# Projecting the gates of a hybrid encoder layer inside differential attention, in eight blocks, with the sigmoid split into exp and a reciprocal

## The chip, the core and the metric

One core of a Trainium2 chip runs the whole kernel. The metric is the device time of one execution in microseconds (us); the kernel before took 1996.61 us as the median of three runs (1993.59 to 2000.27).

## What is computed

One layer of a bidirectional encoder on 512 tokens of width 1024, in float32. The first half of the layer matters here:

```python
h = rms_norm(x, g_mix[l])
z = h @ w_in[l]
z_qa, z_ka, z_va, z_cq, z_ckv, z_kr, z_g = jnp.split(z, IN_OFFSETS, axis=-1)
...
o_a = diff_attention(q_a, k_a, v_a, lam, lam_init, g_subln[l])       # 8 heads, two softmax maps each
o_b = mla_attention(z_cq, z_ckv, z_kr, positions, g_q[l], g_kv[l], w_uq[l], w_ukv[l])   # 8 heads
gates = jax.nn.sigmoid(z_g + b_gates[l]).reshape(b, s, 2, d)
merged = gates[:, :, 0] * (o_a @ w_o_diff[l]) + gates[:, :, 1] * (o_b @ w_o_mla[l])
x = x + merged @ w_out[l]
x = x + moe_ffn(rms_norm(x, g_ffn[l]), ...)                          # top 4 of 32 experts
```

The gates `z_g` are 2048 of the columns of `z`. They are wanted only in `merged`, after both attentions.

## The kernel before, in words

Every float32 product is made of three matmuls, with each operand split into a high part that the fast format holds exactly and the rest: high times high, high times low, low times high. ScalarE makes the high part (`act_split` for weights, a copy), VectorE the low one (`dve_split`, a subtraction). Weights come in chunks of 128 x 2048 elements (1 MB) into four buffers `raw`, and are split into two pairs `whi`/`wlo`.

The stages are written out by hand, one instruction stream for each engine, joined by semaphores:

- The projection runs over groups of 512 columns (`groups_of_projection`, L75; `pe_group`, L445). A group with all 1024 rows is two chunks and 96 matmuls of 512 columns. Its order is: four groups of q and k of differential attention ("rope_da"), two of its values, three of the latents of MLA, four of the gates, and then, from `LATE` on, nine shorter groups or half groups that multiply the normalised, transposed latents `cT_hi`/`cT_lo`. Groups alternate between two sets of four PSUM banks. ScalarE takes a gate group with four `Sigmoid` activations (L2002), and GpSimd stores it to `gT_scratch` in HBM. Ahead of `LATE`, TensorE transposes the latents (L2203) once ScalarE has given a bank set free.
- Differential attention (`one_da` on each engine: L730, L821, L952, L624) runs over 8 heads, each of 4 units of 128 queries. A unit is scores (`pe_scores`, L658, 12 matmuls that go in pairs on half the rows of the array), the row maximum (`dve_top`, L877), two exponentials (`act_exp`, L785), the reciprocal of the sums (L886), a scaled copy (`act_term`, L896), the difference of the two maps (`dve_combine`, L909), its transposition (`pe_turn`, L681, banks 4 and 5 in turn), the high and low copies of it (`act_map` L797, `dve_map` L929). Each half head then gets its product with the values (`pe_values`, L697 to L699, 24 matmuls of 256 columns in a head, bank 6). `pe_squares` (L706) sums the squares of a head into bank 7. The work of a head is spread over its own and the next head's units. `heads_loop` (L525) writes out the first two and the last two heads and loops over those between.
- `sp_attention` (L536) loads q, k and v of the next head into `q_raw`, `k_raw`, `v_raw`, which lie where `hT_hi` (the normalised input, high part) lay, and which MLA uses too. `act_qk` and `pool_qk` split them; POOL is GpSimd.
- MLA (`one_mla`) is laid out in the same way, with 2 units of 2 query tiles a head.
- The output stage (`sp_output` L1032, `pe_output` L1053, `dve_output` L1124): four groups of two chunks (MLA's and differential attention's output weights, two halves of 512 rows each), then the product with `w_out`, first half (`pe_out_front`, 96 matmuls) and then tile by tile (`pe_out_tile`). VectorE splits the two chunks of the next group (L429), multiplies the group's banks with the gates (L1147, L1153), adds (L1155), and after two groups splits the merged rows (L1160). The gates are loaded into one buffer `gstage` (L1042), the next after the last use.
- The mixture of experts takes the rest of the time, from about 780 us on.

## Time and profile before

| | us |
|---|---|
| median of three runs | 1996.61 |
| the profiled execution, its own time | 1999.97 |
| the profiled execution, its span | 1998.1 |
| projection, up to its last matmul | 0 to 427 |
| differential attention, up to MLA's first scores | 427 to 545 |
| MLA | 545 to 664 |
| output stage, up to the tiles of `w_out` | 666 to 775 |
| the rest (routing, experts, final norm) | 775 to 1998 |

Times inside the kernel are counted from the start of the span. A row of the timeline gives the start of an instruction, its duration, its engine and line, what it writes and reads, and in square brackets how long the engine had been idle before it and whose end released it. TensorE's matmuls are pipelined and their recorded durations overlap, so its work is read as the distance from one start to the next. PEclk is the granted clock of TensorE as a share of 2.4 GHz.

### The profile page before, as it was taken

To read this page: it belongs to the slowest core of one execution; us is meant where nothing else is said; L and a number is where in the kernel's file an instruction comes from. 1 tells how busy PE (TensorE), PEld (TensorE's weight loads), DVE (VectorE), ACT (ScalarE), POOL (GpSimd) and SP (SyncE) were. 2 spreads that over 40 slices of the span, in tenths; PEclk is the share of its full clock that TensorE was granted. 3 is DMA by queue.
4 is the path that set the end of the run, shared out by engine and by line. 5 is a ranking of instruction groups with operands and counts; after the bars stand their busy time and mean duration, and the time that the engine had idled before them with its cause. 6 is when DMAs were issued, how large, how long until landed. Compare 5 with 4: busy or idle time off the path is not lost.

```text
span 1998.1 us, 25763 instructions
## 1 busy us (share of the span) xinstructions
PE 1862.7 (93%) x8871; PEld 1537.4 (77%) x8871; DVE 1444.1 (72%) x1121; ACT 1196.0 (60%) x1046; POOL 259.3 (13%) x253
## 2 busy tenths in 40 slices
PE   5999998988887999789999999999999999999993
PEld 4888886766676788668888888888888888888882
DVE  4221312338878644779999999999999999999992
ACT  3332423348855322457777777777777776777772
POOL 0000000012244100421121111101001010100101
PEclk9999998988888999789999999999999999999997
DMA  5333343631222344479999999999999999999993
GB/s 194 127 127 131 106 147 75 204 132 53 69 63 69 142 174 175 160 274 401 389 392 385 395 387 391 390 385 387 381 389 374 392 380 382 384 379 388 375 357 116
DMA packets 184418, 530.67 MB, mean 266 GB/s; under 512 B 21761, under 2 KB 45860, under 8 KB 184374
## 3 DMA queue, kind: packets, MB, share of 16 engines
q1 hardware_dynamic: 169494, 485.13, 64.3%
q0 software_dynamic: 14880, 44.95, 8.1%
q8 instruction: 29, 0.48, 0.1%
q14 instruction: 15, 0.12, 0.0%
HBM read 495.84 MB, written 42.63 MB: 269 GB/s over the span
## 4 chain that ended last, share of the span: by engine, by line
PE 53%; DMA 1%; ACT 1%; issue 1%; DVE 1%; POOL 0%; POOLq 0%; ACTq 0%; DVEq 0%
PE ps L1838 33%; PE ps L1841 17%; PE ps L1824 1%; PE ps L1816 1%; DMA raw<-in_w_down 1%; PE ps L1863 0%; ACT mwhi L1367 0%; DMA y_scratch<-ye,sidx 0%; ACT whi L1367 0%; DVE x L1631 0%; DMA x<-y_scratch 0%; DMA lists<-table_scratch 0%; ACT ye L1392 0%; DVE mwlo L1528 0%; POOL stat L1736 0%
## 5 line engine op out<-in xcount | busy, mean ns | idle before, releaser
L1528 DVE TENSOR_TENSOR wlo<-raw,whi 128x2048 fp32r<-128x2048 f32 x128 | 293.1, 2290 | 23.5 <-ACT whi L1367 22.9
L1528 DVE TENSOR_TENSOR mwlo<-mraw,mwhi 128x2048 fp32r<-128x2048 f32 x128 | 290.2, 2288 | 26.9 <-ACT mwhi L1367 25.0
L429 DVE TENSOR_TENSOR wlo<-raw,whi 128x2048 fp32r<-128x2048 f32 (+2 forms) x46 | 100.5, 2187 | 276.9 <-ACT whi L423 276.4
L1528 DVE TENSOR_TENSOR mwlo<-raw,mwhi 128x2048 fp32r<-128x2048 f32 x128 | 287.3, 2286 | 8.1 <-ACT mwhi L1367 6.3
L1367 ACT ACTIVATE mwhi<-mraw 128x2048 fp32r<-128x2048 f32 x128 | 242.9, 1913 | 80.2 <-DMA mraw<-in_w_down 39.4
L1367 ACT ACTIVATE whi<-raw 128x2048 fp32r<-128x2048 f32 x128 | 245.4, 1918 | 53.2 <-DMA raw<-in_w_down 27.7
L1367 ACT ACTIVATE mwhi<-raw 128x2048 fp32r<-128x2048 f32 x128 | 242.5, 1914 | 20.3 <-PE ps L1841 6.5
L1838 PE MATMUL ps<-mwhi,xT_hi 128*128 128x512 f32 x760 | 239.1, 396 | 7.6 <-DVE mwlo L1528 7.4
L423 ACT ACTIVATE whi<-raw 128x2048 fp32r<-128x2048 f32 (+2 forms) x46 | 84.1, 1833 | 260.2 <-PE ps L470 147.0
L1838 PE MATMUL ps<-mwlo,xT_hi 128*128 128x512 f32 x760 | 235.2, 391 | 0.0
L1841 PE MATMUL ps<-mwhi,xT_lo 128*128 128x512 f32 x760 | 235.2, 391 | 0.0
L1838 PEld LDWEIGHTS ps<-mwhi,xT_hi 128*128 128x128 f32 x760 | 140.9, 189 | 42.7 <-DVE mwlo L1528 12.4
L1838 PEld LDWEIGHTS ps<-mwlo,xT_hi 128*128 128x128 f32 x760 | 143.4, 189 | 30.4
L1841 PEld LDWEIGHTS ps<-mwhi,xT_lo 128*128 128x128 f32 x760 | 143.2, 188 | 30.2
L468 PE MATMUL ps<-whi,hT_hi 128*128 128x512 f32 (+1 forms) x288 | 110.7, 384 | 3.2 <-DVEq L2105 3.2
L470 PE MATMUL ps<-whi,hT_lo 128*128 128x512 f32 (+1 forms) x288 | 110.2, 383 | 0.0
L469 PE MATMUL ps<-wlo,hT_hi 128*128 128x512 f32 (+1 forms) x288 | 110.1, 382 | 0.0
L1379 ACT ACTIVATE xT_hi<-ps 128x1024 fp32r<-128x1024 f32 x33 | 33.8, 1023 | 98.2 <-PE ps L1816 98.1
L877 DVE TENSOR_REDUCE soft<-ps 128x2 f32<-128x1024 f32 x48 | 58.7, 1222 | 40.0 <-PE ps L658 23.4
L1838 PE MATMUL ps<-mwhi,aT_hi 128*128 128x512 f32 x264 | 84.3, 400 | 2.5 <-DVE aT_lo L1586 2.5
L1706 POOL COPY gidx<-lists 128x4 int32 x31 | 16.5, 531 | 517.3 <-PE ps L1816 494.1
L1838 PE MATMUL ps<-whi,xT_hi 128*128 128x512 f32 x264 | 82.3, 393 | 0.0
(316 smaller groups left out, 3771.2 us busy)
## 6 DMA issues: line engine op xcount, KB each, us to landing
raw<-in_w_up SPq DMA_DIRECT2D x126, 1024.0 KB, 9.4
raw<-in_w_gate SPq DMA_DIRECT2D x66, 1024.0 KB, 11.6
mraw<-in_w_down SPq DMA_DIRECT2D x64, 1024.0 KB, 12.4
raw<-in_w_down SPq DMA_DIRECT2D x64, 1024.0 KB, 11.9
mraw<-in_w_gate SPq DMA_DIRECT2D x62, 1024.0 KB, 11.0
raw<-in_w_in SPq DMA_DIRECT2D x24, 1024.0 KB, 5.3
raw<-in_w_uq SPq DMA_DIRECT2D x18, 256.0 KB, 3.7
qkT_scratch<-ostage POOLq DMA_DIRECT2D x4, 1024.0 KB, 8.7
```

Of the source, the lines that this page charges most:

```text
L423: nc.scalar.activation(pair_of(n)[0][:, 0:per * w], raw[n % RAW][:, 0:per * w], ACT.Copy).then_inc(hi_done, 1)
L429: nc.vector.tensor_tensor(pair_of(n)[1][:, 0:per * w], raw[n % RAW][:, 0:per * w], pair_of(n)[0][:, 0:per * w].bitcast(F32), ALU.subtract) ...
L468: nc.tensor.matmul(o, ah, wh[:, kk, :], start=first, stop=False)
L469: nc.tensor.matmul(o, ah, wl[:, kk, :], start=False, stop=False)
L470: mm = nc.tensor.matmul(o, al, wh[:, kk, :], start=False, stop=last)
L877: nc.vector.tensor_reduce(s[:, 0:2], ps[:, 2 * (u % 2):2 * (u % 2) + 2, :], AX_X, ALU.max).then_inc(kd.topped, 1)
L1367: nc.scalar.activation(mwhi[slot_of(g, c, MSPL)][:], mraw[slot_of(g, c, MRAW)][:], ACT.Copy).then_inc(m_hi_done, 1)
L1379: nc.scalar.activation(xT_hi[:].rearrange("p k t -> p (k t)"), ps[:, 6:8, :].rearrange("p b n -> p (b n)"), ACT.Copy).then_inc(x_hi, 1)
L1528: nc.vector.tensor_tensor(mwlo[s][:], mraw[r][:], mwhi[s][:].bitcast(F32), ALU.subtract).then_inc(m_lo_done, 1)
L1816: mm = nc.tensor.transpose(ps[:, 6 + k // 4, (k % 4) * P:(k % 4 + 1) * P], xe[:, k * P:(k + 1) * P], ident[:])
L1838: nc.tensor.matmul(ps[:, bank + n, :], hi[:, k, :], w[s][:, kk * D + 512 * n:kk * D + 512 * n + 512], start=first and w is mwhi, stop=False)
L1841: mm = nc.tensor.matmul(ps[:, bank + n, :], lo[:, k, :], mwhi[s][:, kk * D + 512 * n:kk * D + 512 * n + 512], start=False, stop=last)
```

## The change

- The gates leave the projection's list. The latents' three groups come first, then q and k, then the values, then the groups from `LATE` on.
- A new list of eight gate groups, one to a head, each a single chunk of all 1024 rows by 256 columns. In `pe_attention` a head's 48 gate matmuls (24 for each of two blocks of 128 columns, into banks 5 and 7) stand in four parts of 12 between its units of scores and what follows them; in head 0, 24 stand ahead of the first scores and 24 between the units.
- ScalarE takes each block with `Exp` of the negated sum (two activations of 128 x 512 a head) into `gout`, and GpSimd stores it. VectorE adds 1 and takes the reciprocal of the four loaded 128 x 2048 buffers in the output stage.
- ScalarE and VectorE split one gate chunk in each of heads 0 to 6 (the first ahead of attention).
- Bank 5 and 7 are taken by the gates: differential attention now transposes into bank 4 alone, and its squares go to bank 4 too, four columns a head, copied out by VectorE (`dve_squares`) one head later. `pe_turn` waits for all earlier low copies, and `pe_squares` for the low copy of the head's second transposition.
- The normalised input must stay until the last gate matmul. Differential attention's q, k and v get buffers of their own, over the latents' `cT`, so their first splits and the first load of v wait for the end of the projection; MLA's first load waits for the last gate chunk to be used (`chunk_used, PCH`).
- The loop over differential heads is written out on every engine. The bias columns of the gates are negated once. MLA's rotary key is staged in a buffer of its own.

The diff, cut to its core:

```diff
 def groups_of_projection():
 
     g = []
+    for c in range(0, C_W, 512):
+        g.append(dict(w="w_in", col=C_COL + c, kt=KD, src="h", kind="latent", row=c, n=min(512, C_W - c)))
     for n in range(2 * QK_W // 512):
         g.append(dict(w="w_in", col=512 * n, kt=KD, src="h", kind="rope_da", dst="qkT", row=512 * n, n=512))
     for n in range(QK_W // 512):
         g.append(dict(w="w_in", col=2 * QK_W + 512 * n, kt=KD, src="h", kind="rows", dst="va", row=512 * n, n=512))
-    for c in range(0, C_W, 512):
-        g.append(dict(w="w_in", col=C_COL + c, kt=KD, src="h", kind="latent", row=c, n=min(512, C_W - c)))
-    for n in range(2 * D // 512):
-        g.append(dict(w="w_in", col=G_COL + 512 * n, kt=KD, src="h", kind="gate", dst="gT", row=512 * n, n=512))
...
+def groups_of_gates():
+
+    return [dict(w="w_in", col=G_COL + 2 * P * n, kt=KD, src="h", kind="gate", row=2 * P * n, n=2 * P) for n in range(HEADS)]
...
-        per = 4 if g["kt"] % 4 == 0 else 3
+        per = KD if g["kind"] == "gate" else 4 if g["kt"] % 4 == 0 else 3
...
+                if kd is da:
+                    sp.wait_ge(chunk_used, GCH)
+                sp.dma_start(kd.v_raw[:], values[0]).then_inc(kd.v_in, 16)
+
+            if kd is da:
+                sp.wait_ge(c_lo, NCT + 1)
                 for s in range(2):
                     sp.wait_ge(stored[s], 16 * 3)
                 first_head()
+                for h in range(1, HEADS):
+                    sp.wait_ge(da.hi, da.loads * h)
+                    sp.wait_ge(da.lo, da.loads * h)
+                    for dst, src in qk_of(h):
+                        sp.dma_start(dst, src).then_inc(da.qk_in, 16)
+                    sp.wait_ge(da.v_lo, h)
+                    sp.dma_start(dav_raw[:], values[h]).then_inc(da.v_in, 16)
+                    sp_chunk(sp, GCH + RAW + h - 1)
+                sp_chunk(sp, GCH + RAW + HEADS - 1)
                 return
-            if kd is ml:
-                for s in range(2):
-                    sp.wait_ge(stored[s], 16 * ((len(STORES) - s + 1) // 2))
-                sp.wait_ge(da.hi, 2 * HEADS)
-                sp.wait_ge(da.lo, 2 * HEADS)
-                first_head()
+            for s in range(2):
+                sp.wait_ge(stored[s], 16 * ((len(STORES) - s + 1) // 2))
+            sp.wait_ge(chunk_used, PCH)
+            first_head()
...
+            def store_gate(f):
+                pool.wait_ge(gate_out, f + 1)
+                pool.dma_start(gT_d[f * P:(f + 1) * P, :], gout[f % 2][:]).then_inc(gate_stored[f % 2], 16)
+
             def one_da(h, p, first):
+                if h:
+                    store_gate(2 * h - 1)
                 pool_v(pool, da, h, p)
                 kd, n = next_qk(h, da)
-                pool_qk(pool, kd, n, 1 - p)
+                if kd is da:
+                    pool_qk(pool, kd, n, 1 - p)
+                store_gate(2 * h)
+                if kd is not da:
+                    pool_qk(pool, kd, n, 1 - p)
 
             def one_mla(h, p, first):
                 if isinstance(h, int) and h == 1:
@@ -636,7 +676,9 @@
                     pool_qk(pool, ml, n, 1 - p)
                 pool_v(pool, ml, h, p)
 
-            heads_loop(pool, one_da)
+            for h in range(HEADS):
+                one_da(h, h % 2, h == 0)
+            store_gate(2 * HEADS - 1)
...
+            if kd is da:
+                if T:
+                    pe.wait_ge(da.map_lo, T)
+                if t == 2 and h >= 1:
+                    pe.wait_ge(sq_taken, h)
+            elif first and t == 0:
+                pe.wait_ge(da.map_lo, NT * HEADS)
+                pe.wait_ge(sq_taken, HEADS - 1)
+            elif first and t == 1:
+                pe.wait_ge(gate_out, 2 * HEADS - 1)
+            else:
+                pe.wait_ge(ml.map_lo, T - 1)
+                if is1(h + 1) and t == 2:
+                    pe.wait_ge(sq_taken, HEADS)
             for k in range(NT):
...
+            if h < HEADS - 1:
+                pe.wait_ge(da.map_lo, NT * (h + 1) + 2)
+            else:
+                pe.wait_ge(ml.map_lo, 1)
             for t in range(NT):
-                mm = nc.tensor.matmul(ps[:, 7, bass.ds(NT * h + t, 1)], osq[:, t * P:(t + 1) * P], onec[:, 0:1],
-                                      start=True, stop=True)
+                mm = nc.tensor.matmul(ps[:, 4, t:t + 1], osq[:, t * P:(t + 1) * P], onec[:, 0:1], start=True, stop=True)
...
+            def gate(h, i, k0):
+
+                n = GCH + h
+                if k0 == 0:
+                    pe.wait_ge(lo_done, n + 1)
+                    if h:
+                        pe.wait_ge(gate_out, 2 * h + i - 1)
+                wh, wl = [b[:].rearrange("p (k c) -> p k c", k=KD) for b in pair_of(n)]
+                o = ps[:, 5 + 2 * i, :]
+                for k in (k0, k0 + 1):
+                    w_h, w_l = wh[:, k, i * P:(i + 1) * P], wl[:, k, i * P:(i + 1) * P]
+                    nc.tensor.matmul(o, w_h, hT_hi[:, k, :], start=k == 0, stop=False)
+                    nc.tensor.matmul(o, w_h, hT_lo[:, k, :], start=False, stop=False)
+                    mm = nc.tensor.matmul(o, w_l, hT_hi[:, k, :], start=False, stop=k == KD - 1)
+                if k0 == KD - 2:
+                    mm.then_inc(gate_made if i == 0 else chunk_used, 1)
+
             def one_da(h, p, first):
+                def gates(u):
+                    if first:
+                        gate(h, 1, 2 * u)
+                    else:
+                        gate(h, u // 2, 4 * (u % 2))
+                        gate(h, u // 2, 4 * (u % 2) + 2)
+
+                if first:
+                    for k in range(0, KD, 2):
+                        gate(h, 0, k)
                 pe_scores(pe, da, h, p, 0, first)
+                gates(0)
                 if not first:
                     pe_turn(pe, da, h - 1, 2, False)
                     pe_values(pe, da, h - 1, 1 - p, 0, is1(h))
                 pe_scores(pe, da, h, p, 1, first)
+                gates(1)
                 if not first:
                     pe_turn(pe, da, h - 1, 3, False)
                 pe_scores(pe, da, h, p, 2, first)
+                gates(2)
                 pe_turn(pe, da, h, 0, first)
                 if not first:
                     pe_values(pe, da, h - 1, 1 - p, 1, is1(h))
                 pe_scores(pe, da, h, p, 3, first)
+                gates(3)
...
+            def open_gate(f):
+                if f % 2:
+                    act.wait_ge(chunk_used, GCH + f // 2 + 1)
+                else:
+                    act.wait_ge(gate_made, f // 2 + 1)
+                if f >= 2:
+                    act.wait_ge(gate_stored[f % 2], 16 * (f // 2))
+                nc.scalar.activation(gout[f % 2][:], ps[:, 5 + 2 * (f % 2), :], ACT.Exp,
+                                     bias=cols[:, BG + f:BG + f + 1], scale=-1.0).then_inc(gate_out, 1)
+
             def one_da(h, p, first):
                 if not first:
                     act_term(act, h - 1, 3, False)
                     act_map(act, da, h - 1, 2, is1(h))
+                    open_gate(2 * h - 1)
+                act_exp(act, da, h, 0, first)
+                act_v(act, da, h, p)
+                if h < HEADS - 1:
+                    act_split(act, GCH + h + 1)
...
                     act_take(act, da, h - 1, is1(h))
+                    open_gate(2 * h)
...
                     act_map(act, da, last, 2, False)
                     act_exp(act, ml, h, 0, first)
                     act_map(act, da, last, 3, False)
+                    open_gate(2 * HEADS - 1)
...
+        def dve_squares(dve, h):
+
+            dve.wait_ge(squared, h + 1)
+            nc.vector.tensor_copy(msr[:, NT * h:NT * (h + 1)], ps[:, 4, 0:NT]).then_inc(sq_taken, 1)
+
         def dve_attention(dve, link):
             def one_da(h, p, first):
                 if not first:
                     dve_inverse(dve, h - 1, 3)
                 dve_top(dve, da, h, 0)
+                if h >= 2:
+                    dve_squares(dve, h - 2)
                 if not first:
                     dve_map(dve, da, h - 1, 2)
                     dve_combine(dve, da, h - 1, 3, False)
                 dve_inverse(dve, h, 0)
                 dve_top(dve, da, h, 1)
+                if h < HEADS - 1:
+                    dve_split(dve, GCH + h + 1)
...
+                dve.wait_ge(gate_in, 16 * (n + 1))
+                link(nc.vector.tensor_scalar(gstage[:], gstage[:], 1.0, None, ALU.add))
+                link(nc.vector.reciprocal(gstage[:], gstage[:]))
                 wait_group(dve, j - 1)
                 if g["kind"] == "merge_b":
-                    dve.wait_ge(gate_in, 16 * (n + 1))
                     if n:
                         dve.wait_ge(m_lo, 1)
                     link(nc.vector.tensor_tensor(mtmp[:], bank_set(s), gstage[:], ALU.mult))
...
-                elif g["kind"] == "gate":
-                    wait_stage(act, j)
-                    for f in range(4):
-                        c = BG + g["row"] // P + f
-                        ins = nc.scalar.activation(ostage[store_no[j] % 2][:, f, :], ps[:, 4 * s + f, :], ACT.Sigmoid,
-                                                   bias=cols[:, c:c + 1])
-                        link(ins)
-                    nc.scalar.sem_inc(stage_full, 1)
-                    nc.scalar.sem_inc(set_free[s], 1)
...
                 if j == NPG:
+                    act_split(act, GCH)
+                    act.wait_ge(chunk_used, GCH)
                     act_qk(act, da, 0, 0, None, 0)
...
```

## Rows read from the trace of the kernel before

**Rows 1.** Busy time of each engine in stretches: projection, three attention heads, output stage
```profile
core 0: us, PE busy (x) PEld busy (x) DVE busy (x) ACT busy (x) POOL busy (x), PEclk, DMA share, GB/s
250.00:300.00 50.00, 50.00 (x222) 41.42 (x221) 9.17 (x4) 14.41 (x15) 2.29 (x3) 1.00 0.46 148
...
457.84:501.62 43.78, 35.99 (x217) 27.61 (x216) 36.68 (x72) 38.32 (x89) 11.43 (x9) 0.84 0.18 56
...
690.30:753.70 63.40, 63.40 (x281) 52.50 (x280) 27.05 (x12) 13.23 (x8) 0.00 (x0) 1.00 0.43 152
```
**Rows 2.** Timeline of ScalarE in the projection: the sigmoids of two successive gate groups
```profile
269.02 2.83 ACT L2002 ACTIVATE ostage<-ps,cols 128x512 f32<-128x512 f32 x4
...
290.79 2.83 ACT L2002 ACTIVATE ostage<-ps,cols 128x512 f32<-128x512 f32 x4
```
**Rows 3.** Timeline of TensorE: the latents' transposition, after the last gate group
```profile
313.77 6.22 PE L2203 MATMUL ps<-ident,cbuf 128*128 128x128 f32 x40 [3.15 <-ACTq L2006]
```
**Rows 4.** Timeline of TensorE in one head of differential attention
```profile
492.13 0.50 PE L658 MATMUL ps<-khi,qhi 64*128 64x512 f32 x2
...
493.03 0.66 PE L681 MATMUL ps<-ident,amap 128*128 128x128 f32 x4
493.62 0.50 PE L658 MATMUL ps<-khi,qhi 64*128 64x512 f32 x2
...
496.29 0.36 PE L697 MATMUL ps<-aT_hi,vhi 128*128 128x256 f32 x1
...
497.89 0.50 PE L658 MATMUL ps<-khi,qhi 64*128 64x512 f32 x2
...
500.64 1.05 PE L706 MATMUL ps<-onec,osq 128*128 128x1 f32 x8 [0.21 <-ACT osq L806]
...
501.62 0.50 PE L658 MATMUL ps<-khi,qhi 64*128 64x512 f32 x2
```
**Rows 5.** Timeline of ScalarE and VectorE: the two copies of one transposition
```profile
489.87 0.60 ACT L797 ACTIVATE aT_hi<-ps 128x512 fp32r<-128x512 f32 x1 [0.18 <-PE ps L681]
...
490.50 0.69 DVE L929 TENSOR_TENSOR aT_lo<-ps,aT_hi 128x512 fp32r<-128x512 f32 x1 [0.27 <-ACT aT_hi L797]
```
**Rows 6.** Timeline of all engines where differential attention starts
```profile
428.94 0.50 PE L658 MATMUL ps<-khi,qhi 64*128 64x512 f32 x2 [2.13 <-issue]
...
431.49 1.28 ACT L785 ACT_TABLE_LOAD   x1 [2.77 <-DVE soft L879]
433.75 0.69 ACT L785 ACTIVATE probs<-ps,soft 128x512 f32<-128x512 f32 x1 [0.97 <-DMA vb_scratch<-ostage]
```
**Rows 7.** Groups of ScalarE's instructions: the split of a weight chunk
```profile
L423 ACT ACTIVATE whi<-raw 128x2048 fp32r<-128x2048 f32 x38 | 72.7, 1915 | 212.9 <-PE ps L470 130.2 <-PE ps L477 82.1 <-ACT ostage L2009 0.5
```
**Rows 8.** DMA issues by line (count, KB each, median us to landing): gates, MLA's rotary part
```profile
gstage<-gT_scratch SPq DMA_DIRECT2D x4, 1024.0 KB, 5.6
...
r_raw<-qrT_scratch SPq DMA_DIRECT2D x16, 128.0 KB, 3.7
```
**Rows 9.** Timeline of GpSimd and TensorE: one low part for MLA's first head, its first scores
```profile
538.45 1.30 POOL L617 TENSOR_TENSOR qlo<-q_raw,qhi 128x512 fp32r<-128x512 f32 x1 [2.37 <-ACT qhi L593]
...
545.03 0.77 PE L665 MATMUL ps<-khi,qhi 128*128 128x512 f32 x1
```
**Rows 10.** Timeline of VectorE in the output stage, and TensorE's first tile of `w_out`
```profile
690.49 2.29 DVE L429 TENSOR_TENSOR wlo<-raw,whi 128x2048 fp32r<-128x2048 f32 x1 [8.58 <-ACT whi L423]
...
721.33 2.29 DVE L1160 TENSOR_TENSOR mT_lo<-mtmp,mT_hi 128x2048 fp32r<-128x2048 f32 x1 [2.14 <-ACT mT_hi L1111]
...
762.84 4.49 DVE L429 TENSOR_TENSOR wlo<-raw,whi 128x2048 fp32r<-128x2048 f32 x2
...
775.32 0.39 PE L1072 MATMUL ps<-whi,mT_hi 128*128 128x512 f32 x1
```
**Rows 11.** Single lines of VectorE: ns smallest/median/largest, first and last start, form
```profile
L886 DVE RECIPROCAL soft<-soft x32: 151/166/167, 435.2 to 545.9; 128x2 f32<-128x2 f32 x32
...
L1508 DVE RECIPROCAL stat<-stat x1: 178/178/178, 820.5 to 820.5; 128x4 f32<-128x4 f32 x1
...
L2095 DVE TENSOR_SCALAR xrows<-xrows,stat x4: 748/749/754, 17.3 to 19.3; 128x1024 f32<-128x1024 f32 x4
```

115 lines of the change are left out of this document (67 added, 48 removed).

## The prediction, made before the changed kernel was run

> **What bounds the kernel now.** I read the kernel by stages: first busy time and granted clock in stretches, then TensorE's timeline in each, then what VectorE does where TensorE might come to wait for it. In the projection and in the output stage TensorE is busy without a gap at full clock (2.4 GHz), and VectorE and ScalarE have far more than half of the time free [rows 1]. Two successive gate groups are taken 21.77 us apart, which is 96 matmuls at 0.227 us [rows 2]. Differential attention is another matter. Three heads take 43.78 us, 14.6 us each, of which ScalarE is busy 12.8 and VectorE 12.2, and TensorE stands at a mean clock of 0.84, so part of the time at 1.2 GHz [rows 1]. There the chain score, maximum, exponential, map, transposition bounds, and TensorE has holes. The change takes work from a stage where every microsecond of TensorE counts and puts it into those holes. So the question is how large the holes are, and what the work brings with it.
>
> **The projection.** Four gate groups go: 4 x 21.77 = 87.1 us [rows 2]. The latents' groups are the same matmuls in another place. Their norm (four scalings for each of two parts, on ScalarE and VectorE) has groups of 21.8 us to hide behind as before, since it now runs under the q and k groups; if it did not fit, TensorE would wait at the transposition, where the trace has 3.15 us of waiting for ScalarE's four sigmoids [rows 3]. One copy of the values' group replaces those, about 1 us shorter: -1.0. Sum of the stage: **-88.1 us**.
>
> **A head of differential attention.** TensorE's own work at full clock, from start to start: a unit of scores 0.90 (492.13 to 493.03), a transposition 0.59 (to 493.62), the values of half a head 1.60 (496.29 to 497.89), the squares 0.98 (500.64 to 501.62) [rows 4]. Four units, four transpositions, two halves and the squares are 3.6 + 2.4 + 3.2 + 1.0 = 10.1 us. So the holes are 14.6 - 10.1 = 4.5 us a head, 36 us in all: less than half of the 87 us that are to go there. The gates add 48 x 0.227 = 10.9 us a head, and the program becomes 21.0 us. ScalarE gets one chunk split of 1.9 us [rows 7] and two activations of 0.7 [rows 6]: 12.8 + 3.3 = 16.1 us. VectorE gets a split of 2.2 [rows 10] and a small copy: 14.6 us. **TensorE becomes the bound of a head.**
>
> Three edits add a wait. The squares share bank 4 with the transpositions and wait until the one issued just before them is copied twice. A copy pair takes 0.18 + 0.60 + 0.69 us after the transposition's end [rows 5], 1.5 us, in which nothing else stands in TensorE's program: the next head's scores are queued behind it. The single bank for transpositions costs nothing else, since 2.7 us of gate matmuls or 1.6 us of values stand between two of them. The third is the order on VectorE. ScalarE copies a transposition until 5.0 us into the head, then come the gate (0.6), two exponentials (1.4), v (0.5) and the split (1.9): 9.4. VectorE then splits (2.3), makes a low copy (0.65) and a map (0.75): 13.1 us, for a transposition that TensorE wants at 13.6. It just fits; I put 0.2 us on it. A head: 21.0 + 1.5 + 0.2 = **22.7 us**. Heads 1 to 6: 136.2 us.
>
> What hides ScalarE's and VectorE's extra work is TensorE's longer program. POOL's two extra stores a head are released late and nobody waits for them but the block after next. SP's chunk loads stand behind the loads of q, k and v, a head early.
>
> **Head 0.** Before, scores start 2.3 us after the last matmul of the projection (426.7 to 428.94) [rows 6]. Now the two high copies of q and k wait for that matmul, ahead of the copy that frees the banks: +1.3. Then come 24 gate matmuls, 5.4 us, before the first scores, which end at 9.9. The maximum, the exponentials, v, the chunk split, the gate's exponential and the scaled copy follow one another on ScalarE, up to 16.7 us; TensorE's transposition can start at 18.6, after VectorE has split the chunk, and the next head follows the second transposition at **22.6 us**. One part is saved: the table load of 1.28 us ahead of the first exponential [rows 6], since no sigmoid has come between; it is not in my 22.6. The Trainium skill ("ScalarE: Activation LUTs", section "What ACT_TABLE_LOAD costs") puts a change of set at about 2.66 us with its drain; by that the head would be 1.4 us better than before in this point.
>
> **Head 7, and MLA's first load.** ScalarE's stream has the split of MLA's q and k in the middle of head 7, behind the second exponential. Before, they were loaded a head ahead. Now the load waits for the last gate matmul, 19.4 us into the head, and the four transfers are queued and landed (3.7 us for the last, issued over some 1.5) [rows 8] at about 24.5. Behind this wait on ScalarE stand the scaled copy, the map and two exponentials, and TensorE waits for their transposition. Then POOL: it splits MLA's operands only after storing a gate block that ScalarE makes late, at 30.2 us. Three subtractions of 1.3 us [rows 9] end at 35.1, and MLA's first scores start there. **35.1 us** instead of 22.7. MLA's first head has one more exponential: +0.7.
>
> Sum: from the projection's last matmul to MLA's first scores 22.6 + 136.2 + 35.1 = 193.9, and 1.5 more for slow-clock stretches behind the two large holes (2.6 and 9.5 us); before it was 545.03 - 426.7 = 118.3 [rows 6, 9]. **+77.1 us**, with MLA's 0.7 **+77.8**.
>
> **The output stage.** Here VectorE had to spare, and gets four additions and four reciprocals of 128 x 2048. An addition is like the scaling of 1024 elements in 0.75 us, so 1.4 [rows 11]. A reciprocal of that size isn't in the trace. With 2 elements it takes 166 ns, with 4 it takes 178 [rows 11]: 6.0 ns for each more, 12.4 us for 2048. The ends are 2.3 us, if it goes like a two-input operation [rows 10], and 27.8 us, by the 151 ns of the smallest of the first row (13.5 ns an element). I take 12.4, the slope of the medians. 
> VectorE's chain from 690.49 to the split that releases the first tile of `w_out`: eight splits of 2.2, eight multiplications, additions and low copies of 2.25, two waits of 2.14 for ScalarE [rows 10], makes 39.9; with the gates' load of 5.6 us behind each last use [rows 8] 1.8 us stick out; with four times (1.4 + 12.4 + 0.3 for two links) = 56.4 the sum is 98.1. It ends at 788.6, and the tile started at 775.32 [rows 10]. **+13.3 us**. TensorE waits in between, but that lies within. The point from which it costs anything is a reciprocal of about 9 us, and beyond it each microsecond costs four. The experts' first weights are then loaded later, with over 20 us of cover.
>
> **Sum.** -88.1 + 77.8 + 13.3 = +3.0 us. The profiled execution took 1999.97, so 2003; it was 3.4 us above the median of the runs, 1996.61, which becomes 1999.6. **Forecast 2000 us**: the gain in the projection is given back twice, in heads that TensorE now bounds and at the reciprocals.
>
> **Rivals.** *A, the reciprocal is cheap.* If it runs near one element a cycle (2.3 us), the output stage costs nothing: 1999.6 - 13.3 = 1986 us, faster. For it: my slope rests on 12 ns between two kinds of very short instructions. Against it: a cheap reciprocal would show 2 ns there. *B, the reciprocal is dearer, and VectorE bounds the output stage outright.* It decides from 9 us on; at 8.5 ns an element, between my slope and the steep one, it takes 17.5 us and the stage 13.3 + 4 x 5.1 = 33.7: 2020 us, slower. *C, TensorE's clock stays at 0.84 in attention* [rows 1]: 21.0/0.84 is 25.0 us a head, +4.0 for seven heads: 2028 us. Against it: the share of TensorE's time in use rises from 70% to 93%, and the stages without holes ran at 1.00. *D, the gates cost what they cost before*, the heads being longer by all of 10.9 us and the stalls: 25.5 + 2 us a head, +34, about 2034. It would need a chain that the gate matmuls delay in full; the transpositions that wait on VectorE's split are the only candidate.
>
> **How the numbers follow.** Main case 0.60, A 0.17, B 0.14, C 0.06, D 0.03. The error of the main case is one of the head (21.3 to 24 us: the stall and the edge at VectorE's split, -8 to +8 us over seven heads) and one of the slope (5.5 to 7 ns: -4 to +8). A measurement tells about 0.3% here, 6 us. Of the main case 0.40 lies within it, 0.15 above, 0.05 below; A gives 0.13 faster and 0.04 within; B, C and D are slower. Faster 0.18, same 0.44, slower 0.38. The range takes in A at 1986 and B at 2020: **1985 to 2020**. The main case's own range is 1990 to 2013.
>
> **What would show it.** In the trace after: scores of MLA's first head 75 to 80 us further from the projection's last matmul than before; heads 1 to 6 spaced by 22 to 23.5 us, with PEclk at 1.00 and about 1.5 us idle ahead of the squares; ScalarE idle for some 12 us in head 7, waiting for a DMA of `r_raw`; RECIPROCAL rows of 12 to 13 us; TensorE waiting 6 to 8 us for `wlo` in the output stage. The forecast is wrong if a reciprocal takes 2 or over 15 us, or if heads are spaced by more than 24 us.

## The result, and the profile after

The changed kernel takes 2018.4 us (median of 4 runs, 2016.29 to 2019.39), the kernel before 1997.1 beside it (1993.59 to 2000.27). The ratio is 1.0106, with a 95% interval of 1.0087 to 1.0125: slower by 21 us. That lies inside the range of 1985 to 2020, but it isn't the forecast of 2000, it is outside the main case's own range of 1990 to 2013, and the outcome taken as likeliest (no change that can be measured) did not come.

The profiled execution of after took 2016.29 us with a span of 2014.5; before it was 1999.97 and 1998.1. So the traces differ by 16.4 us where the medians differ by 21, as the profiled execution of after is the fastest of its four and that of before lies above its median. The sums below are of the traces.

| Stretch | before, us | after, us | difference | forecast |
|---|---|---|---|---|
| start to the projection's last matmul | 426.43 | 336.70 | -89.7 | -88.1 |
| from there to MLA's first scores | 118.60 | 204.10 | +85.5 | +77.1 |
| MLA, to the output's first matmul | 121.37 | 120.98 | -0.4 | +0.7 |
| output, to VectorE's first addition to `x` (tile 0) | 114.63 | 133.61 | +19.0 | +13.3 |
| the rest of the span | 1217.1 | 1219.1 | +2.0 | 0 |
| sum | | | +16.4 | +3.0 |

**Attention.** Busy time by stretches of after (the number behind a stretch is its length in us, PEclk is the mean granted clock of TensorE): five heads, 409.00 to 413.20 behind the squares, the last head, and the output stage:
```profile
core 0: us, PE busy (x) PEld busy (x) DVE busy (x) ACT busy (x) POOL busy (x), PEclk, DMA share, GB/s
383.82:504.16 120.34, 112.82 (x601) 87.60 (x600) 76.00 (x130) 79.47 (x161) 24.82 (x25) 0.93 0.30 103
409.00:413.20 4.20, 4.20 (x14) 3.33 (x13) 1.46 (x3) 0.00 (x0) 0.00 (x0) 0.65 0.00 0
504.16:540.80 36.64, 24.06 (x121) 18.52 (x120) 14.05 (x23) 14.34 (x32) 6.09 (x6) 0.78 0.13 44
661.78:795.39 133.61, 118.72 (x506) 97.13 (x507) 107.21 (x35) 26.28 (x14) 2.38 (x9) 0.95 0.40 142
```
A head is 120.34 / 5 = 24.07 us, where [rows 1] had 14.6 and the forecast 22.7. ScalarE is busy for 15.9 of it and VectorE for 15.2 (forecast 16.1 and 14.6). TensorE's clock isn't at 1.00 throughout, and the second row tells where it is low. The timeline of TensorE in after (start, duration, and in brackets the idle time ahead and what ended it) shows the edge of two heads:
```profile
404.86 0.60 PE L733 MATMUL ps<-ident,amap 128*128 128x128 f32 x4
406.97 1.02 PE L762 MATMUL ps<-onec,osq 128*128 128x1 f32 x8 [1.50 <-DVE aT_lo L1035]
407.92 0.50 PE L700 MATMUL ps<-dakhi,daqhi 64*128 64x512 f32 x2
...
410.45 0.63 PE L798 MATMUL ps<-hT_hi,whi 128*128 128x512 f32 x1
410.88 0.63 PE L799 MATMUL ps<-hT_lo,whi 128*128 128x512 f32 x1
...
412.06 0.39 PE L799 MATMUL ps<-hT_lo,whi 128*128 128x512 f32 x1
412.29 0.39 PE L800 MATMUL ps<-hT_hi,wlo 128*128 128x512 f32 x1
```
L762 is the squares. Their wait of 1.50 us is the one foretold. Behind it, and after the squares, stands what was not: matmuls start .43 us apart instead of .227, TensorE's lower level (1.2 GHz), until about 412. The pattern stands in every head from the second on, and in those of e1, e3 and e6 below, which leave this place as it is.

**The last head.** ScalarE, GpSimd and TensorE in head 7 of after, from three timelines; L623 is the copy of MLA's first operands, L647 their low parts, L707 MLA's first scores:
```profile
530.53 0.63 ACT L623 ACTIVATE qhi<-q_raw 128x512 fp32r<-128x512 f32 x1 [12.84 <-DMA r_raw<-qrT_scratch]
...
536.48 0.55 POOL L656 DMA_DIRECT2D gT_scratch<-gout  x1 [22.01 <-ACT gout L917]
537.04 1.29 POOL L647 TENSOR_TENSOR qlo<-q_raw,qhi 128x512 fp32r<-128x512 f32 x1
...
534.73 1.11 PE L733 MATMUL ps<-ident,amap 128*128 128x128 f32 x4 [9.46 <-DVE amap L1015]
538.14 1.84 PE L762 MATMUL ps<-onec,osq 128*128 128x1 f32 x8 [2.30 <-DVE aT_lo L1035]
540.80 0.79 PE L707 MATMUL ps<-khi,qhi 128*128 128x512 f32 x1 [0.82 <-POOL rlo L647]
```
This is the chain that was forecast: ScalarE stands for 12.84 us behind the load, GpSimd takes up the low parts after it has stored a gate block, and the head is 36.64 us long (forecast 35.1).

**The output stage.** Groups of VectorE's instructions in this stretch of after (count, busy us and mean ns), and what TensorE waited for in it (us in total, times, longest; DVEq is VectorE's sequencer):
```profile
L1264 DVE RECIPROCAL gstage<-gstage 128x2048 f32<-128x2048 f32 x4 | 51.8, 12953 | 0.1
...
L1263 DVE TENSOR_SCALAR gstage<-gstage 128x2048 f32<-128x2048 f32 x4 | 4.9, 1223 | 1.4 <-DMA gstage<-gT_scratch 1.4
```
```profile
PE ps L491 <- DVE wlo L445: 8.5, 2, 6.8
PE ps L1192 <- DVEq L1275: 6.4, 1, 6.4
```
A reciprocal takes 12.95 us; 12.4 was forecast from two forms of 166 and 178 ns [rows 11]. The wait of 6.8 us for `wlo` was foretold (6 to 8 us). The second is not in the forecast: L1192 is the first matmul of output tiles 2 and 3, and it waits for the banks of the last merge group, which VectorE gives back at L1275 behind the fourth reciprocal:
```profile
761.62 12.95 DVE L1264 RECIPROCAL gstage<-gstage 128x2048 f32<-128x2048 f32 x1
774.61 2.29 DVE L1274 TENSOR_TENSOR gstage<-ps,gstage 128x2048 f32<-128x2048 f32 x1
...
783.68 4.49 DVE L445 TENSOR_TENSOR wlo<-raw,whi 128x2048 fp32r<-128x2048 f32 x2
```
```profile
777.01 0.80 PE L1192 MATMUL ps<-wohi,mT_hi 128*128 128x512 f32 x1 [6.37 <-DVEq L1275]
...
778.46 0.63 PE L1192 MATMUL ps<-wohi,mT_hi 128*128 128x512 f32 x1
778.89 0.63 PE L1193 MATMUL ps<-wolo,mT_hi 128*128 128x512 f32 x1
...
789.66 0.39 PE L1192 MATMUL ps<-whi,mT_hi 128*128 128x512 f32 x1
```
VectorE has the first of its last two splits ready at about 786, but TensorE comes to tile 0 only at 789.66, as it had 48 matmuls to make from 777.01. They take 12.65 us where 48 x 0.227 is 10.9, since those up to about 780.6 again start .43 us apart. The path that ended last was reciprocal, multiplication, bank, those matmuls; I had followed the one through VectorE's splits.

### The profile page after: what moved, and what is told of

It is laid out like the page before. It is cut to its first block, busy times and chain, and to the rows that moved or that the text cites. A ratio compares the mean times of both kernels' runs of the same rounds, so it can differ in the third digit from the quotient of the medians.

```text
span 2014.5 us, 25567 instructions
## 1 busy us (share of the span) xinstructions
PE 1859.7 (92%) x8871; PEld 1529.4 (76%) x8871; DVE 1511.0 (75%) x1138; ACT 1190.2 (59%) x1044; POOL 260.7 (13%) x265
## 4 chain that ended last, share of the span: by engine, by line
PE 53%; DMA 2%; DVE 0%; issue 0%; ACT 0%; POOL 0%; POOLq 0%; SPq 0%; ACTq 0%; DVEq 0%
PE ps L1959 34%; PE ps L1962 17%; PE ps L1937 1%; PE ps L1945 1%; DMA y_scratch<-x 1%; PE ps L1984 0%; DMA xe<-h_scratch,gidx 0%; DMA y_scratch<-ye,sidx 0%; DVE x L1752 0%; DMA x<-y_scratch 0%; DMA lists<-table_scratch 0%; DVE mwlo L1649 0%; ACT mwhi L1488 0%; POOL stat L1857 0%; DVE aT_lo L1707 0%
## 5 line engine op out<-in xcount | busy, mean ns | idle before, releaser
L1959 PEld LDWEIGHTS ps<-mwhi,xT_hi 128*128 128x128 f32 x760 | 140.7, 188 | 40.6 <-DVE mwlo L1649 10.9
L1500 ACT ACTIVATE xT_hi<-ps 128x1024 fp32r<-128x1024 f32 x33 | 33.8, 1024 | 109.6 <-PE ps L1937 109.6
L886 ACT ACTIVATE aT_hi<-ps 128x512 fp32r<-128x512 f32 x64 | 36.7, 593 | 85.6 <-PE ps L733 85.6
L1035 DVE TENSOR_TENSOR aT_lo<-ps,aT_hi 128x512 fp32r<-128x512 f32 x64 | 42.6, 686 | 56.9 <-ACT aT_hi L886 56.9
```

What stands on the lines that cost most here:

```text
L886: nc.scalar.activation(aT_hi[:, :, t * P:(t + 1) * P], ps[:, 4 + t % kd.turn_banks, :].rearrange("p (k q) -> p k q", k=NT), ACT.Copy).then ...
L1035: nc.vector.tensor_tensor(aT_lo[:, :, sl], ps[:, 4 + t % kd.turn_banks, :].rearrange("p (k q) -> p k q", k=NT), aT_hi[:, :, sl].bitcast(F3 ...
L1959: nc.tensor.matmul(ps[:, bank + n, :], hi[:, k, :], w[s][:, kk * D + 512 * n:kk * D + 512 * n + 512], start=first and w is mwhi, stop=False)
```

## The experiments

In the expectations "the changed kernel" is after. "Less than after" is worked out from the ratios to the kernel before, (1.0106 - ratio) x 1997, and is uncertain by about 4 to 5 us. Heads are counted from 0. Output stretch means the fourth line of the first table, in the run's own trace.

| Run | ratio, 95% interval | against after, us | heads 2 to 6, us | head 7, us | output stretch, us |
|---|---|---|---|---|---|
| after | 1.0106 (1.0087 to 1.0125) | | 24.07 | 36.64 | 133.61 |
| e1, sigmoid on ScalarE | 1.0006 (0.9991 to 1.0021) | -20.0 | 24.12 | 36.78 | 114.64 |
| e2, squares in bank 6 | 1.0008 (0.9994 to 1.0022) | -19.6 | 20.80 | 35.37 | 133.54 |
| e3, MLA's load | 1.0040 (1.0024 to 1.0055) | -13.2 | 24.04 | 26.09 | 133.65 |
| e5, all three | 0.9850 (0.9826 to 0.9874) | -51 | 20.81 | 24.62 | 114.59 |
| e6, half reciprocals | 1.0027 (1.0011 to 1.0043) | -15.8 | 24.10 | 36.93 | 116.24 |
| e10, filled wait | 1.0008 (0.9994 to 1.0023) | -19.6 | 21.29 | 35.17 | 135.22 |

### e1: the sigmoid on ScalarE in the output stage
```
-nc.scalar.activation(gout[f % 2][:], ps[:, 5 + 2 * (f % 2), :], ACT.Exp, bias=..., scale=-1.0)
+nc.scalar.activation(gout[f % 2][:], ps[:, 5 + 2 * (f % 2), :], ACT.Identity, bias=..., scale=-1.0)
 # act_output, behind the splits of each of four groups
+    act.wait_ge(gate_in, 16 * (n + 1))
+    nc.scalar.activation(gstage[:], gstage[:], ACT.Sigmoid, scale=-1.0).then_inc(gate_opened, 1)
 # dve_output
-    link(nc.vector.tensor_scalar(gstage[:], gstage[:], 1.0, None, ALU.add))
-    link(nc.vector.reciprocal(gstage[:], gstage[:]))
+    dve.wait_ge(gate_opened, n + 1)
```

> The changed kernel with one part undone: attention stores the gates' logits (an Identity with the bias in place of the exponential), and in the output stage ScalarE, which has half of its time free there, makes one Sigmoid of 128 x 2048 of each staged block; VectorE's four additions and four reciprocals are gone. Theory (VectorE's chain of additions and reciprocals bounds the output stage): the stretch from the stage's first matmul to tile 0's first step falls from 133.6 us to the 114.6 of the kernel before, so 18 to 20 us less in all, 1998 to 2001. Rival (the stage is longer for another reason too, the late load of the staged gates behind each last use, or contention): only part of it goes, 8 to 14 us. One more change of table is in it, 1.3 us, beside TensorE's work.

The median is 2002.3 us beside 2001.4 of before. The output stretch is 114.64 us, that of before to a hundredth (114.63); both waits of TensorE are gone. So all 19 us of the stage come from VectorE's additions and reciprocals, not from the later loads. The timeline of ScalarE in e1 shows what the same gates cost there:
```profile
688.07 1.92 ACT L439 ACTIVATE whi<-raw 128x2048 fp32r<-128x2048 f32 x1 [8.96 <-PE ps L493]
690.01 1.28 ACT L1236 ACT_TABLE_LOAD   x1
691.30 1.92 ACT L1236 ACTIVATE gstage<-gstage 128x2048 f32<-128x2048 f32 x1
```

### e2: the squares in another bank
```
-            if h < HEADS - 1:
-                pe.wait_ge(da.map_lo, NT * (h + 1) + 2)
-            else:
-                pe.wait_ge(ml.map_lo, 1)
-                mm = nc.tensor.matmul(ps[:, 4, t:t + 1], osq[:, t * P:(t + 1) * P], ...)
+                mm = nc.tensor.matmul(ps[:, 6, t:t + 1], osq[:, t * P:(t + 1) * P], ...)
```

> The changed kernel with the squares written to the values' bank (bank 6, free by then) instead of the transpositions' bank, so that they need not wait for the two copies of the transposition before them. Theory (TensorE's 1.50 us of standing still costs itself and, behind it, about 3.5 us at half clock): both go, each head from 24.06 to about 21.2 us, 7 such places, 18 to 21 us less in all, with the granted clock at 1.00 where the next head's first scores and gate matmuls ran .43 us apart. Rival 1 (the slow clock has another cause, such as the short one-column matmuls themselves): 1.5 us a place, 10 to 11 us less, and the clock stays at 0.65. Rival 2 (the next wait, for VectorE's low copy at the transposition of the head before, takes its place): 0 to 5 us less.

Heads are 20.80 us apart, 3.27 less than in after, where the wait itself is 1.50. TensorE has no gap left, and its clock is full:
```profile
402.80:465.22 62.42, 62.42 (x362) 49.46 (x362) 45.32 (x79) 47.67 (x97) 14.91 (x15) 1.00 0.34 114
```
The squares are the same eight one-column matmuls here, so they don't lower the clock. Whether it is the standing still was left to e10.

### e10: the wait kept, the gap filled
```
 # one_da, heads 1 to 6
-                gates(3)
+                gate(h, 1, 4)
                 pe_turn(pe, da, h, 1, first)
+                gate(h, 1, 6)
                 pe_squares(pe, h - 1)
```

> The changed kernel with one edit of TensorE's order in heads 1 to 6: the last 6 gate matmuls (1.4 us) come between the second transposition and the squares instead of ahead of the transposition. Bank, wait and work are as they were. Theory (standing still is what costs, 1.5 us of it and then the half clock): both go, heads of 20.8 to 21.2 us, 16 to 19 us less than the changed kernel, nearly all that the squares in another bank gave. Rival 1 (the squares or the wait itself, not the idle time, set the clock): the clock stays at about 0.65 for 3.5 us, 1.4 us a head, 8 to 9 us less. Rival 2 (the transposition now comes too early for VectorE's map and waits in turn): 0 to 8 us less.

In the timeline of TensorE in e10, six gate matmuls stand where TensorE had stood still, of the wait 0.20 us is left, and what follows runs at full clock:
```profile
421.93 0.60 PE L733 MATMUL ps<-ident,amap 128*128 128x128 f32 x4
422.28 0.48 PE L798 MATMUL ps<-hT_hi,whi 128*128 128x512 f32 x1
...
424.12 1.02 PE L762 MATMUL ps<-onec,osq 128*128 128x1 f32 x8 [0.20 <-DVE aT_lo L1041]
...
426.32 0.40 PE L799 MATMUL ps<-hT_lo,whi 128*128 128x512 f32 x1
426.55 0.39 PE L800 MATMUL ps<-hT_hi,wlo 128*128 128x512 f32 x1
```
The head is 21.29 us, and the gain is that of e2. Bank, copies and wait are as in after; only the idle time is nearly gone, and the slow stretch with it. So at this place the slow stretch needs the idle time, and together they cost 2.8 us a head.

The length of a gap alone doesn't settle it, though. In after, TensorE's first transposition in head 0 and a matmul of the output stage come behind gaps that are longer, and the matmuls behind both start .23 us apart:
```profile
356.78 0.66 PE L733 MATMUL ps<-ident,amap 128*128 128x128 f32 x4 [1.78 <-DVE amap L1015]
...
358.84 0.39 PE L800 MATMUL ps<-hT_hi,wlo 128*128 128x512 f32 x1
359.07 0.40 PE L798 MATMUL ps<-hT_hi,whi 128*128 128x512 f32 x1
...
707.31 0.47 PE L491 MATMUL ps<-om_hi,whi 128*128 128x512 f32 x1 [1.72 <-DVE wlo L445]
```
In e2 the same gap of 1.78 us in head 0, at 356.12, is followed by a granted clock of 0.67 (356.10 to 361.00). The squares, eight matmuls of one column, stand behind the gap of 1.50 us and not behind these; gap and squares together were followed by the low level in all six heads of after, e1, e3 and e6. What decides behind a gap without squares isn't shown, and a gap of 1.50 us with other work behind it wasn't tested at this place.

### e3: MLA's first operands
```
-            sp.wait_ge(chunk_used, PCH)
+            sp.wait_ge(rows_free, 1)          # counted when head 7's gate(h, 1, 2) is done
             first_head()
 # act one_da, h == HEADS - 1: act_next taken from behind act_exp(1) to here
                 act_term(act, h, 2, first)
+                act.wait_ge(chunk_used, PCH)
+                act_next(da, h, p)
                 act_map(act, da, h, 1, first)
```

> The changed kernel with MLA's first operands taken differently in head 7 alone: their loads start when the third quarter of the gate matmuls is done (what they overwrite is read no more), and ScalarE's three high copies stand behind the third exponential pair and the second gate instead of ahead of the scaled copy that TensorE waits for. Theory (head 7 is long because ScalarE stands behind the load, and then POOL behind ScalarE): ScalarE's 12.8 us wait is gone, MLA's first scores start about 11 us earlier, head 7 goes from 36.6 to about 25.6 us; 10 to 12 us less in all. Rival (POOL's three subtractions behind the load are the limit in any order): only the 4.7 us by which the load is early.

The trace has head 7 at 26.09 us and MLA's first scores 193.4 us behind the projection's last matmul, 10.7 less than in after (the ratios give 13.2, which agrees within their uncertainty). ScalarE's long wait is gone. GpSimd's low parts are still the last thing, and the squares' wait ends next to them:
```profile
527.78 1.27 POOL L648 TENSOR_TENSOR qlo<-q_raw,qhi 128x512 fp32r<-128x512 f32 x1 [1.64 <-ACT qhi L624]
...
530.23 1.72 POOL L648 TENSOR_TENSOR rlo<-r_raw,rhi 128x512 fp32r<-128x512 f32 x1
```
```profile
530.09 1.84 PE L763 MATMUL ps<-onec,osq 128*128 128x1 f32 x8 [2.62 <-DVE aT_lo L1042]
532.00 0.79 PE L708 MATMUL ps<-khi,qhi 128*128 128x512 f32 x1
```

### e6: half of each reciprocal
```
-link(nc.vector.reciprocal(gstage[:], gstage[:]))
+link(nc.vector.reciprocal(gstage[:, 0:2, :], gstage[:, 0:2, :]))      # and the addition likewise
```

> The changed kernel with additions and reciprocals on half of each staged block, 128 x 1024 in place of 128 x 2048 (the other half of the gates is left as the exponential, so the output is not the reference's). A reciprocal should take 6.4 to 6.5 us. Theory (VectorE's chain costs only from a reciprocal of about 9 us on, as the prediction had it): the whole gain of the run without reciprocals is there already, 18 to 20 us less than the changed kernel. Rival (each microsecond of it delays a bank that TensorE waits for, from the first on): half of that, 9 to 11 us less.

The output stretch is 116.24 us: 17.4 of the 19.0 are gone with half of the work, and TensorE waits only 1.3 us. Half of the reciprocal's columns take:
```profile
L1264 DVE RECIPROCAL gstage<-gstage 128x1024 f32<-128x1024 f32 x4 | 26.2, 6553 | 0.1
```
So there is a point from which a reciprocal costs, as the prediction had it, and it isn't proportional: the rival's 9 to 11 us are excluded. If each microsecond beyond the point costs four, an estimate is that 12.95 - 19.0/4 = 8.2 us of a reciprocal are free, not 9; that 6.55 us still leave 1.6 says that the point isn't sharp. The 17.4 us of the trace and the 15.8 us of the ratios are both under the 18 to 20 expected, with 18 inside the ratios' uncertainty.

### e5: the three together
The edits are those of e1, e2 and e3.

> The changed kernel with the three edits of the first runs together: Sigmoid on ScalarE in the output stage, the squares in the values' bank, MLA's first operands loaded early and copied late. Theory (the three costs lie in three stages one behind the other, so they add): 19.8 + 19.6 + 13.2 us less than the changed kernel by the ratios of their own runs, about 52 us less; 1.6% below the kernel before, a ratio of 0.984. Rival (they overlap, the next limit is close behind each): 35 to 45 us less than the changed kernel, 0.988 to 0.993 of the kernel before.

The median is 1969.0 us beside 1998.3 of before: 1.5% faster than the kernel before. The three gains add (20.0 + 19.6 + 13.2 = 52.8, measured 51). Stretches of e5, in the columns of the first such view: heads 1 to 6, MLA, output:
```profile
359.94:484.77 124.83, 124.83 (x721) 98.90 (x720) 91.98 (x158) 96.85 (x195) 29.86 (x30) 1.00 0.36 124
...
509.39:632.39 123.00, 96.62 (x553) 83.05 (x553) 94.34 (x143) 66.14 (x141) 45.34 (x38) 0.89 0.21 63
632.39:746.98 114.59, 114.59 (x506) 94.90 (x507) 50.59 (x26) 35.16 (x19) 2.37 (x9) 1.00 0.51 188
```
TensorE is now busy without a gap in six heads and in the output stage. A head of 20.8 us for 14.6 is what remains as the price of the whole move: the gates' matmuls, their splits and exponentials, and the single bank.

### e7 and e11: each costly part alone, in the kernel before
e7 has the transpositions of differential attention in one bank, and nothing else of the change:
```
-            if not first or t >= 2:
-                pe.wait_ge(kd.map_lo, T - 1)
+            if kd is da and not (first and t == 0):
+                pe.wait_ge(da.map_lo, T)
+            elif kd is ml and (not first or t >= 2):
+                pe.wait_ge(kd.map_lo, T - 1)
 # bank 4 + t % 2 becomes bank 4 for kd is da, in pe_turn, act_map, dve_map
 # pe_squares
+                pe.wait_ge(da.map_lo, NT * (h + 1) + 2)
```

> The kernel before with one part of the change alone: differential attention's transpositions in one bank instead of two, each waiting for the two copies of the one ahead of it, and the squares waiting for the copies of the transposition before them. Nothing of the gates moves. Theory (the single bank costs only the wait at the squares where little else stands between transpositions: 1.5 us, and slow clock behind it): a head goes from 14.6 to 16 to 17.5 us, 11 to 22 us more in all. Rival (the holes of a head hide it): 0 to 4 us more.

2015.5 us beside 1998.3, ratio 1.0091 (1.0063 to 1.0118): 18 us slower without a single gate moved. Heads are 17.05 us. The timeline of TensorE at the squares and in the scores behind them:
```profile
490.12 1.86 PE L712 MATMUL ps<-onec,osq 128*128 128x1 f32 x8 [2.12 <-DVE aT_lo L935]
491.91 0.80 PE L658 MATMUL ps<-khi,qhi 64*128 64x512 f32 x2
492.50 0.63 PE L658 MATMUL ps<-klo,qhi 64*128 64x512 f32 x2
```
In [rows 4] the squares waited 0.21 us and took 1.05; here it is 2.12 and 1.86, and the scores after them run at the lower level. In the trace MLA's first scores start 15.7 us later than before (560.77 for 545.03).

e11 has the exponential, the addition and the reciprocal alone; the gates stay in the projection (the bias columns are negated too, which isn't shown):
```
-... ps[:, 4 * s + f, :], ACT.Sigmoid, bias=cols[:, c:c + 1])
+... ps[:, 4 * s + f, :], ACT.Exp, bias=cols[:, c:c + 1], scale=-1.0)
+                dve.wait_ge(gate_in, 16 * (n + 1))
+                link(nc.vector.tensor_scalar(gstage[:], gstage[:], 1.0, None, ALU.add))
+                link(nc.vector.reciprocal(gstage[:], gstage[:]))
                 wait_group(dve, j - 1)
```

> The kernel before with the other part of the change alone: the gates, still projected where they were, are stored as the exponential, and VectorE adds 1 and takes the reciprocal of each staged block of 128 x 2048 in the output stage. Theory (VectorE's chain, as in the changed kernel): 18 to 20 us more than the kernel before, with four reciprocals of 12.95 us and a wait of 6 to 7 us at the output's second pair of tiles. Rival (in the changed kernel part of the stage's 19 us came from the moved latents or the chunks' new order): 10 to 14 us more.

2016.5 us beside 1998.4, ratio 1.0083 (1.0059 to 1.0108), about 17 us (12 to 22 by the interval); the output stretch is 133.70 us, +19.1. TensorE's waits in it are those of after:
```profile
PE ps L475 <- DVE wlo L429: 8.5, 2, 6.8
PE ps L1072 <- DVEq L1157: 6.3, 1, 6.3
```

### e4, e8, e9, e12: what a head is with few of its gate matmuls
These four kernels leave out work, so their gates are wrong, and each ran once. They are read for the spacing of heads alone. e4 multiplies only the last of eight row blocks of the gates in heads 1 to 7:
```
                 for k in (k0, k0 + 1):
+                    if h and k < KD - 1:
+                        continue
```

> The changed kernel without 42 of the 48 gate matmuls in each of heads 1 to 7 (only the last of eight row blocks is multiplied, so the gates are not those of the reference); the splits, the exponentials, the stores and all waits stay. Theory (TensorE bounds a head, by 21.0 us of own work, 1.5 us of standing still and 1.4 us of half clock): ScalarE's 16.1 us and the chain take over, a head is 16 to 18 us, and the whole is 45 to 55 us shorter. Rival (the gates come on top of a chain that is 14.6 us long whatever TensorE does): a head is 14.5 to 15 us, 60 to 65 us less.

It took 2005.1 us, and heads are 20.7 us (the middle one of five; the last two are 21.2 and 22.6): both expectations failed. With 9.5 us of TensorE's work gone, only 3.4 went. Something else was nearly as long. e8 shrinks the splits of the gates' chunks as well:
```
+            if GCH <= n < PCH and n > GCH + 1:
+                w = w // 32                    # act_split and dve_split
```

> The changed kernel with 6 of 48 gate matmuls a head, as in the run before, and the splits of the gates' chunks cut to a thirty-second of their width on ScalarE and VectorE (so the gates are not those of the reference). The run with 6 matmuls alone had heads of 20.7 us. Theory (there the chain through ScalarE's split of 1.9 us, VectorE's of 2.3 and the map that is queued behind them took over as the bound, with a TensorE wait of 3.4 us for that map): heads of 16.5 to 17.5 us, 20 to 28 us less than that run. Rival (the single bank and the exponentials make the 20.7): heads of 19.5 us or more.

1995.7 us, heads of 20.55 us: the theory fell, the splits alone are not what holds that kernel. It waits at the squares, now for 2.42 us, and 1.68 us for the copy of the squares before the next transposition, at a mean clock of 0.75 (three heads). So e9 was e4 with the squares moved as in e2:

> The changed kernel with 6 of 48 gate matmuls a head in heads 1 to 7 (so the gates are not those of the reference) and the squares in the values' bank. With the squares in the transpositions' bank the 6 matmuls left heads of 20.7 us, with a wait of 2.4 to 2.9 us ahead of the squares, one of 1.7 us for the copy of the squares ahead of the next transposition, and a granted clock of 0.83. Theory (these two waits and the slow clock, not ScalarE's or VectorE's load, made the 20.7): heads of 15.5 to 17 us, so that the 9.5 us of gate matmuls cost 4 to 5 us of a head's 20.8. Rival (the rest of the single bank's waits and the exponentials make it): 19 us or more.

1983.3 us, but heads of 20.3 us (the first of five is 18.3), inside the rival's range: that alone isn't it either. Its timelines of ScalarE, VectorE and TensorE show what is left:
```profile
444.54 1.93 ACT L439 ACTIVATE whi<-raw 128x2048 fp32r<-128x2048 f32 x1
...
446.79 2.28 DVE L445 TENSOR_TENSOR wlo<-raw,whi 128x2048 fp32r<-128x2048 f32 x1
...
449.59 1.71 DVE L1013 SCALAR_TENSOR_TENSOR amap<-probs,soft,aterm 128x512 f32<-128x512 f32 x1
...
451.56 0.84 PE L733 MATMUL ps<-ident,amap 128*128 128x128 f32 x4 [3.93 <-DVE amap L1013]
```
TensorE waits 3.93 us for a map that is queued behind VectorE's split of 2.28 us, which starts 0.3 us after ScalarE's has ended. The map itself takes about 1.7 us here and in two more heads, instead of 0.74. The last run takes away both, squares as in e2 and splits as in e8:

> The changed kernel with 6 of 48 gate matmuls a head, the squares in the values' bank, and the splits of the gates' chunks cut to a thirty-second of their width (so the gates are not those of the reference). Few matmuls with the squares moved gave heads of 20.3 us, few matmuls with small splits 20.6 us. Theory (two chains of nearly the same length each hide the other: the one through the splits and the map queued behind them, the one through the squares' waits at half clock): only with both gone does the head fall, to 15.5 to 17.5 us. Rival (the single bank, the gates' exponentials and their slow clock make 20 us by themselves): 19 us or more.

1975.3 us, heads of 17.07 us, as expected. So with few gate matmuls the head has two chains of 20.3 to 20.6 us, one through the chunk's splits and one through the squares, and each hides what the other is worth:

| head with 6 of 48 gate matmuls, us | squares in bank 4 | squares in bank 6 |
|---|---|---|
| full splits | 20.7 (e4) | 20.3 (e9) |
| small splits | 20.55 (e8) | 17.07 (e12) |

With all the gate matmuls and the squares in bank 6 it is 20.80 (e2), where TensorE's program (forecast 21.0) bounds. The 20.3 of e9 can't be set beside it as the length of the splits' chain, since e9 has a mean clock of 0.83 and the slowed map in it. Between e12 and e2 stand 9.5 us of matmuls and the full splits, for 3.7 us of a head. What holds e12 at 17.07 wasn't taken apart; TensorE still waits 2.95 us for the copy of the squares in each of its heads and 1.38 for a map.

## Why the prediction was right or wrong

**What bounds the kernel, and the projection: right.** -89.7 us for -88.1. The holes of a head did not suffice, and TensorE became the bound: in e2 and e5 it is busy without a gap, 20.80 us a head for the 21.0 counted. ScalarE's 15.9 us a head are near the 16.1 counted, VectorE's 15.2 are 0.6 above. Head 7 went by the mechanism foretold (e3), 1.5 us longer (36.64 for 35.1).

**The head: the mechanism was right, its size was not.** The failed step is "21.0 + 1.5 + 0.2 = 22.7". The squares' wait was named, put at its place and sized to a hundredth (1.50). But it was costed as 1.5 us alone. What it takes with it is about 1.8 us more of matmuls at the lower clock level (24.07 - 20.80 - 1.50, by e2; e10 gives 2.8 in all). I gave "1.5 more for slow-clock stretches behind the two large holes" once for the whole stage, though [rows 1] showed a mean clock of 0.84 in heads whose gaps were small. Heads 1 to 6 take 142.8 us for 136.2, so 6.6 more; head 0 adds 2.0 (24.6 for 22.6) and head 7 1.5, and the 1.5 put for the clock and 0.3 at the starting row go off: 8.3 of the stage's 8.4 us. Two of the prediction's own signs came out against it: PEclk in these heads was to be 1.00 and is 0.93, and "more than 24 us" a head was to show it wrong, which 24.07 does by a hair.

**"The single bank for transpositions costs nothing else": it holds in after, and not in the kernel before.** With gate matmuls between, TensorE in after waits for nothing else in a head. Without them the single bank and the squares' wait cost 2.5 us a head in the kernel before (e7), and 18 us in all. The reciprocals cost about 17 us there (e11). Each of the two is a price of the change's design that is paid even where the gates stay in the projection.

**"It just fits; I put 0.2 us on it": it fits, and the 0.2 us did not come.** TensorE never waits for a map in heads 1 to 6 of after. e4 and e9 show waits of up to 3.9 us for that map once TensorE's program is shortened; how much shorter it could become before they begin wasn't measured.

**The output stage: the mechanism right, the size short by 5.7 us.** The slope of the medians (6.0 ns an element) gave 12.4 us for the 12.95 measured, so four times 0.55 is 2.2 us; the addition was 0.2 cheaper than put. VectorE's chain alone would have made the stage about 15.2 us longer (its split is ready 124.1 us into the stage, where before the tile started at 108.9). The other 3.8 us are the step "TensorE waits in between, but that lies within". It doesn't: the last of these waits, 6.4 us for the banks behind the fourth reciprocal, stands ahead of 48 matmuls that must come before tile 0, and 1.8 us of the 3.8 are their start at the lower clock level, for which the sum had no term. The deciding point exists (e6), at some 8 us instead of 9.

**The reciprocal and the table load.** The traces show a reciprocal of 12.95 us for 2048 elements and 6.55 for 1024, so 6.25 ns for each more. The Trainium skill ("VectorE: DVE Perf Modes", section "First, the fixed hardware budget") gives the iterative divide a repeat count of 8. The estimates from it were 17.1 us for a reciprocal and 32 us for the stage; the measurements, 12.95 and 19.0, decide against that size, while the direction (a dear reciprocal, against this change) agrees. In e1 ScalarE's work before the table load ends at 689.99, the load takes 1.28 us from 690.01, and the sigmoid starts at 691.30. The Trainium skill ("ScalarE: Activation LUTs", section "What ACT_TABLE_LOAD costs") puts a change of set at about 2.66 us, about 1.28 of load and 1.38 of drain. The load agrees; of a drain these rows show nothing, and the change of set takes 1.31 us. The 1.28 us of a load ahead of the first exponential [rows 6] did go with the change.

**The rivals.** A, the cheap reciprocal: excluded at 12.95 us. B, a reciprocal of 17.5 us, with 2020 us: the figure is near what came, but the reciprocal is 12.95 us, so the mechanism isn't B's. It was B that stretched the range to 2020, and so it is by luck that 2018.4 lies within it; the main case ended at 2013. C, the clock at 0.84 throughout, 25.0 us a head: the mean is 0.93 and the head 24.07, a little nearer to C than to the forecast. D, gates that cost in full, 25.5 us a head and the stalls: a head is 24.07 with its stall and 20.80 without (e2).

**Where the expected gain went.** In e5 differential attention is 174.0 us long (335.36 to 509.39) for 118.6 before. These 55 us are the price of the gates in their new place, against the 88 to 90 us that the projection saves; some 30 us were the change's to keep, and e5 keeps them (a ratio of 0.985). The changed kernel gave it back three times: at the squares (20 us), at the reciprocals (20) and at MLA's load (13).

## What to carry to other kernels

A wait of an engine that sets the pace is priced at its length and what the clock does after it: look at the spacing of the matmuls behind the gap, since gaps of like length can differ in it, and fill the gap with independent matmuls (e10) or remove its cause (e2). When work is moved into holes, list every chain of the stage with its length, not only the one that ends last; taking one away shows nothing where a second is as long, so remove them together once (e12). Where a range is the union of a main case and its rivals, a time inside it doesn't confirm the main case. A division over large tiles belongs on the engine with time to spare, in a form that it has as a function (e1).
